# Two thirds of the adaLN weight blocks move into the mixer loop, and modulation is computed as columns

## The diff under test

Only the first four blocks (shift and scale of the mixer) are loaded and computed in the head. The other eight follow inside the mixer loop, one behind each of the tiles 0 to 7, through one buffer that lies where `lng` and `lnb` are loaded later. Each block is now multiplied the other way round: 128x128 pieces of the weights are the stationary operand and the conditioning vector is the moving one, 32 matmuls of one column, which gives modulation columns directly. Gates are broadcast by four fp32 matmuls of a matrix of ones with a diagonal matrix. The folding of `w_out` moves to the tiles 2 to 9, and the three small `mod2` operations go behind the loop. The scheduler's model gets one DMA time line per issuing engine in place of a common one.

```diff
-        dma_free = [0.0]
+        dma_free = {}
...
-                tstart = max(issue_end, dma_free[0])
-                dma_free[0] = tstart + o.nbytes / dma_bw
-                o.t_end = dma_free[0] + dma_lat
+                tstart = max(issue_end, dma_free.get(e, 0.0))
+                dma_free[e] = tstart + o.nbytes / dma_bw
+                o.t_end = dma_free[e] + dma_lat
...
+    A.off = _sv - 2 * D * 4
+    adab_late = A.alloc([8, 512], BF16, "adab_late")
...
-    ada_order = [0, 1, 2, 3, 6, 7, 8, 9, 4, 5, 10, 11]
+    ada_order = [0, 1, 2, 3, 4, 5, 6, 7, 8, 9, 10, 11]
...
+    def ada_buf(ai):
+        if ai < NADB:
+            return adab[ai], "adab%d:" % ai
+        return adab_late, "adab_late:"
...
     for ai in range(NADB):
         issue_ada_dma(ai)
-    issue_win(2)
...
-                ins = e.matmul(ps[b][0:1, :], lhsT=sc_bf[:, kc:kc + 1], rhs=adab[ab][:, kc, :], start=(kc == 0), stop=(kc == 7))
...
+    issue_win(100)
+    def ada_block(ai):
+            blk = ada_order[ai]
+            abuf, akey = ada_buf(ai)
+            late = ai >= NADB
+            b = (ai % 2) if not late else 4
+            if late:
+                issue_ada_dma(ai)
+
+            def mm_ada(e, abuf=abuf, b=b):
                 ins = None
+                for c in range(4):
+                    for kc in range(8):
+                        ins = e.matmul(ps[b][:, c:c + 1], lhsT=abuf[:, kc, c * 128:(c + 1) * 128], rhs=sc_bf[:, kc:kc + 1],
+                                       start=(kc == 0), stop=(kc == 7))
                 return ins
+            P.op("pe", mm_ada, reads=["sc_bf:", akey], writes=["ps%d" % b], dur=2.2)
...
+                P.op("dve", (lambda e, c0=c0, a0=a0, b=b, plus1=plus1: e.scalar_tensor_tensor(
+                    out=modT[:, c0:c0 + 4], in0=ps[b][:, 0:4], scalar=plus1, in1=abT[:, a0:a0 + 4], op0=ALU.add, op1=ALU.add)),
...
+                gb = 3 if not late else 7
...
+                for c in range(4):
+                    db = c % 2
+                    P.op("dve", (lambda e, c=c, db=db: e.tensor_scalar(out=dg[db], in0=identf, scalar1=gcol[:, c:c + 1], scalar2=None, op0=ALU.mult)),
+                         reads=["gcol:", "identf:"], writes=["dg%d:" % db], dur=0.3)
+                    P.op("pe", (lambda e, c=c, db=db, gb=gb: e.matmul(ps[gb][:, c * 128:(c + 1) * 128], lhsT=one_f, rhs=dg[db], start=True, stop=True)),
+                         reads=["dg%d:" % db, "one_f:"], writes=["ps%d" % gb], dur=0.3)
...
+    for ai in range(NADB):
+        ada_block(ai)
...
     for tb in range(NB):
         x_load(tb)
-        for kc in range(8):
-            if kc * NB // 8 == tb:
-                wout_fold(kc)
         for dc in range(8):
-            x_transpose(tb, dc, ([7, 5, 6, 4][dc % 4] if tb == 0 else (4 if dc % 2 == 0 else 7)))
+            x_transpose(tb, dc, ([7, 5, 3, 4][dc % 4] if tb == 0 else (4 if dc % 2 == 0 else 7)))
         for t in range(4):
             tile(tb * 4 + t)
             conv(tb, t)
+            if NADB + tb * 4 + t < NAB:
+                ada_block(NADB + tb * 4 + t)
+            if 2 <= tb * 4 + t < 10 and NT >= 10:
+                wout_fold(tb * 4 + t - 2)
```

More of the change, by code:

```diff
@@ L360, in build @@
     modT = A.alloc([32], F32, "modT")
+    gcol = A.alloc([4], F32, "gcol")
+    dg = [A.alloc([128], F32, "dg%d" % i) for i in range(2)]
     lnT = A.alloc([16], F32, "lnT")
@@ L366, in build @@
     lnb = A.alloc([D], F32, "lnb")
+    _sv = A.off
+    A.off = _sv - 2 * D * 4
+    adab_late = A.alloc([8, 512], BF16, "adab_late")
+    assert A.off <= _sv
+    A.off = _sv
     Z0 = A.off
@@ L406, in build @@
     adab = [A.alloc([8, 512], BF16, "adab%d" % i) for i in range(NADB)]
-    mrow = [A.alloc([512], F32, "mrow%d" % i) for i in range(2)]
     A.off = ZB
@@ L446, in build @@
     P.dma(sp, lambda e: e.dma_start(out=lnT[:, 8:16], in_=ln1bT_d), writes=["lnT:b"])
-    P.dma(sp, lambda e: e.dma_start(out=G_m, in_=adabg_d[0:1, :].partition_broadcast(128)[:, 0, :]), writes=["Gm:"])
-    P.dma(sp, lambda e: e.dma_start(out=G_f, in_=adabg_d[1:2, :].partition_broadcast(128)[:, 0, :]), writes=["Gf:"])
     P.dma(sp, lambda e: e.dma_start(out=identb, in_=identb_d), writes=["identb:"])
@@ L471, in issue_win @@
                 win_issued[0] += 1
+    def ada_buf(ai):
+        if ai < NADB:
+            return adab[ai], "adab%d:" % ai
+        return adab_late, "adab_late:"
     def issue_ada_dma(ai):
         blk = ada_order[ai]
-        ab = ai % NADB
-        P.dma("pool", (lambda e, blk=blk, ab=ab: e.dma_start(out=adab[ab], in_=adaw_v[:, :, blk * 512:(blk + 1) * 512])),
-              writes=["adab%d:" % ab], nbytes=2 * 1024 * 1024)
+        buf, key = ada_buf(ai)
+        P.dma("pool", (lambda e, blk=blk, buf=buf: e.dma_start(out=buf, in_=adaw_v[:, :, blk * 512:(blk + 1) * 512])),
+              writes=[key], nbytes=2 * 1024 * 1024)
@@ L505, in mm_vec @@
-                return ins
[L506 to L527, removed]
@@ L528, in build @@
-    P.op("dve", lambda e: e.tensor_tensor(out=mod2[:, 8:16], in0=mod2[:, 8:16], in1=modT[:, 16:24], op=ALU.add),
-         reads=["mod2:b", "modT:b"], writes=["mod2:b"], dur=0.1)
+                for c in range(4):
+                    for kc in range(8):
+                        ins = e.matmul(ps[b][:, c:c + 1], lhsT=abuf[:, kc, c * 128:(c + 1) * 128], rhs=sc_bf[:, kc:kc + 1],
+                                       start=(kc == 0), stop=(kc == 7))
+                return ins
+            P.op("pe", mm_ada, reads=["sc_bf:", akey], writes=["ps%d" % b], dur=2.2)
@@ new lines, in ada_block @@
+            a0 = blk * 4
+            if blk in vec_col:
+                c0 = vec_col[blk]
+                plus1 = 1.0 if blk in (2, 3, 8, 9) else 0.0
+                P.op("dve", (lambda e, c0=c0, a0=a0, b=b, plus1=plus1: e.scalar_tensor_tensor(
+                    out=modT[:, c0:c0 + 4], in0=ps[b][:, 0:4], scalar=plus1, in1=abT[:, a0:a0 + 4], op0=ALU.add, op1=ALU.add)),
+                    reads=["abT:"], writes=["ps%d" % b, "modT:%d" % blk], dur=0.15)
+            else:
+                G, gkey, half = gate_dst[blk]
+                gb = 3 if not late else 7
+                P.op("dve", (lambda e, a0=a0, b=b: e.tensor_tensor(out=gcol, in0=ps[b][:, 0:4], in1=abT[:, a0:a0 + 4], op=ALU.add)),
+                     reads=["abT:"], writes=["ps%d" % b, "gcol:"], dur=0.15)
+                for c in range(4):
[4 more added lines that the diff above has]
+                         reads=["dg%d:" % db, "one_f:"], writes=["ps%d" % gb], dur=0.3)
+                P.op("dve", (lambda e, G=G, half=half, gb=gb: e.tensor_copy(out=G[:, half * 512:(half + 1) * 512], in_=ps[gb])),
+                     writes=["ps%d" % gb, gkey + "%d" % half], dur=0.7)
@@ L531, in build @@
+    for ai in range(NADB):
+        ada_block(ai)
+    MODT = ["modT:%d" % b_ for b_ in (0, 1, 2, 3)]
+    MODF = ["modT:%d" % b_ for b_ in (6, 7, 8, 9)]
     P.op("dve", lambda e: e.memset(U32, 0.0), writes=["U32:"], dur=0.7)
@@ L690, in wout_fold @@
         P.op("pool", lambda e: e.tensor_tensor(out=wout[:, kc, :], in0=wstage, in1=G_m, op=ALU.mult),
-             reads=["wstage:", "Gm:"], writes=["wout:%d" % kc], dur=c_pool(1024))
+             reads=["wstage:", "Gm:0", "Gm:1"], writes=["wout:%d" % kc], dur=c_pool(1024))
     for tb in range(NB):
         x_load(tb)
-        for kc in range(8):
-            if kc * NB // 8 == tb:
-                wout_fold(kc)
         for dc in range(8):
-            x_transpose(tb, dc, ([7, 5, 6, 4][dc % 4] if tb == 0 else (4 if dc % 2 == 0 else 7)))
+            x_transpose(tb, dc, ([7, 5, 3, 4][dc % 4] if tb == 0 else (4 if dc % 2 == 0 else 7)))
         for t in range(4):
@@ L702, in build @@
             conv(tb, t)
+            if NADB + tb * 4 + t < NAB:
+                ada_block(NADB + tb * 4 + t)
+            if 2 <= tb * 4 + t < 10 and NT >= 10:
+                wout_fold(tb * 4 + t - 2)
+    if NT < 10:
+        for kc in range(8):
+            wout_fold(kc)
     P.dma(sp, lambda e: e.dma_start(out=lng, in_=ln1g_d.partition_broadcast(128)[:, 0, :]), writes=["lng:"])
     P.dma(sp, lambda e: e.dma_start(out=lnb, in_=ln1b_d.partition_broadcast(128)[:, 0, :]), writes=["lnb:"])
+    P.op("dve", lambda e: e.tensor_tensor(out=mod2[:, 0:8], in0=lnT[:, 0:8], in1=modT[:, 24:32], op=ALU.mult),
+         reads=["lnT:g"] + MODF, writes=["mod2:s"], dur=0.1)
+    P.op("dve", lambda e: e.tensor_tensor(out=mod2[:, 8:16], in0=lnT[:, 8:16], in1=modT[:, 24:32], op=ALU.mult),
+         reads=["lnT:b"] + MODF, writes=["mod2:b"], dur=0.1)
+    P.op("dve", lambda e: e.tensor_tensor(out=mod2[:, 8:16], in0=mod2[:, 8:16], in1=modT[:, 16:24], op=ALU.add),
+         reads=["mod2:b"] + MODF, writes=["mod2:b"], dur=0.1)
     def ln_tile(n, L_, xnx, xkey, dst, dst_key, affine=True):
@@ L790, in build @@
             P.op("pool", (lambda e, fi=fi, wsb=wsb: e.tensor_tensor(out=wd_s[:, fi, :], in0=wst3[wsb], in1=G_f, op=ALU.mult)),
```

(2 more changed lines are left out.)

## The program it belongs to

```python
# D_MODEL = 1024, BATCH = 8, SEQ = 2048, DEPTH = 1, D_FF = 2816
sc = jax.nn.silu(c)
mod = sc @ ada_w[layer] + ada_b[layer]            # 6 x 1024 values per sequence
shift_m, scale_m, gate_m, shift_f, scale_f, gate_f = [
    m[:, None, :] for m in jnp.split(mod, N_MOD, axis=-1)]
h = x * (1.0 + scale_m) + shift_m
mix = _hybrid_mixer(h, w_in[layer], conv_w[layer], w_out[layer])   # short conv + retention
x = _layernorm(DN_ALPHA * x + gate_m * mix, ln1_g[layer], ln1_b[layer])
h = x * (1.0 + scale_f) + shift_f
ff = _swiglu(h, w_gate[layer], w_up[layer], w_down[layer])
x = _layernorm(DN_ALPHA * x + gate_f * ff, ln2_g[layer], ln2_b[layer])
```

## The kernel as it stood

| what | value |
|---|---|
| time, median of 2 runs | 1052.62 us (1041.14 and 1064.1) |
| profiled execution, its own time | 1041.34 us |
| its span on the slowest core (core 6) | 1039.4 us |
| spans of the 8 cores | 1027.1 to 1039.4 us |
| mean granted TensorE clock, core 6 | 0.914 of full speed |
| PE / DVE / POOL / ACT busy | 81% / 42% / 30% / 22% of the span |

### One profiled run, no edit

How to read it: one execution, slowest core, us unless ns; L and a number is a source line. 1 busy time by engine, 2 the same in 40 slices (tenths; PEclk the granted TensorE clock), 3 DMA queues, 4 the chain that set the end, 5 groups by cost and what they waited for, 6 DMA issues and landing times.

```text
span 1039.3 us, 12224 instructions; the slowest of 8 cores (1027.1 to 1039.4 us)
## 1 busy us (share of the span) xinstructions
PE 844.8 (81%) x4128; PEld 401.7 (39%) x4128; DVE 440.6 (42%) x771; ACT 229.2 (22%) x357; POOL 315.6 (30%) x273
## 2 busy tenths in 40 slices
PE   1410768989989899778775999999999999999970
PEld 0100314444544544334432444444444444344430
DVE  0000011875757756457894111332112332135795
ACT  0000003243352532225640111000111001112221
POOL 4000102531221231213596711003411002644455
PEclk9955657998999999989997999999999999999995
DMA  9999994413140111354324544201743324965122
GB/s 183 154 158 158 159 203 139 130 59 112 62 142 31 62 61 52 62 141 103 122 82 101 61 42 41 21 1 42 141 40 32 30 21 41 162 63 100 61 87 116
DMA packets 95837, 93.01 MB, mean 89 GB/s; under 512 B 63136, under 2 KB 82848, under 8 KB 95776
## 3 DMA queue, kind: packets, MB, share of 16 engines
q0 software_dynamic: 80080, 35.13, 29.3%
q1 hardware_dynamic: 15696, 57.10, 16.7%
HBM read 118.96 MB, written 8.39 MB: 123 GB/s over the span
## 4 chain that ended last, share of the span: by engine, by line
PE 68%; DMA 9%; DVE 8%; issue 5%; another core or an unknown queue 5%; ACT 3%; POOL 1%; POOLq 0%; DVEq 0%; ACTq 0%; SPq 0%
PE ps L807 30%; PE ps L828 13%; PE ps L590 9%; DMA arena<-ada_w 7%; PE ps L559 7%; PE ps L738 4%; PE ps L490 2%; DVE arena L745 1%; DMA arena<-x 1%; DVE arena L725 1%; DVE arena L712 1%; PE ps L549 1%; DVE arena L771 1%; ACT arena L552 1%
## 5 line engine op out<-in xcount | busy, mean ns | idle before, releaser
L807 PE MATMUL ps<-arena 128*128 128x512 bf16 x1408 | 310.9, 383 | 17.4 <-DVE arena L816 15.0
L807 PEld LDWEIGHTS ps<-arena 128*128 128x128 bf16 x1408 | 138.6, 99 | 187.4 <-issue 24.6
L828 PE MATMUL ps<-arena 128*128 128x512 bf16 x704 | 154.4, 379 | 3.4 <-DVE arena L816 3.4
L816 DVE TENSOR_TENSOR arena<-ps,arena 128x512 bf16<-128x512 f32 x88 | 56.7, 686 | 218.6 <-ACT arena L814 217.0
L814 ACT ACTIVATE arena<-ps 128x512 f32<-128x512 f32 x88 | 47.8, 595 | 356.0 <-PE ps L807 356.0
L590 PE MATMUL ps<-arena 128*128 128x512 bf16 x512 | 116.9, 383 | 5.0 <-ACT arena L552 5.0
L490 PE MATMUL ps<-arena 128*1 128x512 bf16 x96 | 41.4, 609 | 92.3 <-DMA arena<-ada_w 92.1
L828 PEld LDWEIGHTS ps<-arena 128*128 128x128 bf16 x704 | 68.8, 98 | 86.8 <-issue 3.9
L793 POOL DMA_DIRECT2D arena<-w_gate x29 | 26.4, 910 | 213.9 <-PE ps L807 200.6
L559 PE MATMUL ps<-arena 128*128 128x512 bf16 x384 | 88.9, 379 | 0.5 <-DVE arena L581 0.5
L790 POOL TENSOR_TENSOR arena<-arena 128x1024 bf16<-128x1024 f32 x22 | 58.2, 2655 | 74.0 <-PE ps L828 60.7
(11 more groups left out here) (78 smaller groups left out, 831.9 us busy)
## 6 DMA issues: line engine op xcount, KB each, us to landing
arena<-x SPq DMA_DIRECT2D x32, 512.0 KB, 4.6
arena<-ada_w POOLq DMA_DIRECT2D x12, 1024.0 KB, 36.8
arena<-rope SPq DMA_DIRECT2D x16, 768.0 KB, 4.2
arena<-w_down SPq DMA_DIRECT2D x22, 512.0 KB, 3.9
out<-arena SPq DMA_DIRECT2D x16, 512.0 KB, 2.6
arena<-w_gate POOLq DMA_DIRECT2D x29, 256.0 KB, 4.4
arena<-w_up POOLq DMA_DIRECT2D x29, 256.0 KB, 5.4
arena<-w_in POOLq DMA_DIRECT2D x7, 1024.0 KB, 69.8
```

The costliest lines, as they stand in the source:

```text
L807: ins = e.matmul(ps[pb + gu * 2 + b], lhsT=wgu[wb][:, gu, kc, :], rhs=h2T[:, kc, t0:t0 + 512], start=(kc == 0), stop=(kc == 7))
L816: P.op("dve", (lambda e, b=b, t0=t0: e.tensor_tensor(out=aT[:, fi, t0:t0 + 512], in0=ps[pb + 2 + b], in1=sgate[sb_][:, b * 512:(b + 1) * 5 ...
L828: ins = e.matmul(ps[pb + half], lhsT=aT[:, fi, n * 128:(n + 1) * 128], rhs=wd_s[:, fi, half * 512:(half + 1) * 512], start=(fi == 0), stop ...
```

## On the chip

New time over old: 0.9563, so faster.

The changed kernel takes 996.95 us (median of 11 executions), the kernel before 1042.55 us (median of 10). The ratio is 0.9563, with a 95% interval of 0.9544 to 0.9583: 4.4% faster. The profiled execution took 998.89 us, with a span of 997.0 us on core 7, the slowest; the eight cores span 982.2 to 997.0 us.

The account below looks back on a forecast made before the run. The prediction took weight transfers through one queue to bound the kernel ahead of the mixer, and TensorE to bound the mixer. Its sum was 1041 - 75 + 30 - 3 = 993 us, 8 times in 10 between 970 and 1018 us.

Parts of the forecast that it names:

- 75 us off the head: Ahead of the mixer: eleven blocks queued instead of 19, about 7.9 us each, so projections start at about 93 us, not 168.
- 30 us of TensorE work moved into the mixer: In the mixer: eight late blocks at 3.2 us, 25 us in all, plus 4.5 us for four gate blocks, all counted.
- Small stalls paid for by the foldings: In the mixer: about 5 us of buffer and bank stalls, offset by output-weight folding leaving tile 0's normalisation path (8.39 us).
- The strongest way to the other side: In the mixer: TensorE stands about 11 us at each of 8 late blocks sharing one buffer, 88 us back, about 1084 us.

## Afterwards

### Why the prediction was right, and where its terms were not

**The main cause.** Eight of the twelve modulation blocks no longer stand between the start and the mixer, and they cost TensorE little where they went. The first tile projection starts 76.4 us earlier (169.0 to 92.6 us, means of the eight cores), 51.1 us of that are left at the first FFN matmul (525.8 to 474.7 us), and 46.3 us at the end (1034.7 to 988.4 us). Both halves of the change are needed for it: with all twelve blocks left in the head, in column form, two executions took 1037.2 and 1041.4 us, hardly a gain (3.9 us as a mean of the cores); with the blocks deferred but each computed as a row, as before, the kernel took 1021.8 us, about 19 us less than before; both together 997 us. The scheduler's new DMA model is no part of the gain: with the old one an execution took 995.9 us.

**The terms, as means of the cores.** The forecast was 75 us gained ahead of the mixer, 30 us of TensorE work added in it, 3 us gained from stalls against foldings, nothing behind: 48 us in all. Measured were 76.4 us gained, TensorE 8.7 us busier and 16.5 us idler between the first tile projection and the FFN, and 4.7 us lost in the FFN: 46.3 us in all. The sum held because a term that was too large stood where two that were missing belonged, and that is luck.

**75 us off the head: the size right, partly by luck.** The prediction reckoned 7.9 us a block and eleven blocks ahead of the mixer, so a start at 93 us in place of 168 us; 92.6 us was measured. The mechanism, blocks taken out of the queue, is as it said. But the first tile projection did not wait for eleven blocks. A late block was issued ahead of five of the seven projection blocks, and the block that the first projection needed was the tenth of the queue, landed at 93.4 us on core 7: 9.1 us a block from the 2.7 us at which the first wait begins. Fewer blocks at a higher price gave the same start. The eleventh and the twelfth landed at 100.5 and 109.5 us, and TensorE waited for the last one until 109.6 us. With that late block issued only behind the last projection block, nothing was gained (988.9 us against 988.2 us without, both with the foldings of `w_out` held behind tiles 7 to 14).

**30 us of TensorE work moved into the mixer: mis-sized.** The prediction priced 32 one-column matmuls at the mean duration of one weight load, 99 ns, hence 3.2 us a block. In the trace 32 of them pass in 0.94 us. On core 7 the seven blocks behind the first tile projection cost 6.69 us and their three gates 4.39 us: 11.1 us; with the eighth, computed ahead of it, 13.4 us in place of 30. The Trainium skill, page "TensorE: Matmul & The Clock Gate", section "LDWEIGHTS (loading the stationary operand)", gives the time of a weight load in nanoseconds as its columns over 1.2, by estimate 107 ns for 128 columns. The single load in the trace of the changed kernel agrees (105 ns), but the stream of them does not cost that: 29 ns a pair. The gates were priced a little too low: 281 ns was read from the transposes of x, one record each; a gate's fp32 matmul stands in the trace as two records (24 for the twelve matmuls of three gates) and took 366 ns.

**Small stalls paid for by the foldings: wrong.** The prediction held that 5 us of stalls would be offset by 8 us, as folding of `w_out` no longer stood ahead of tile 0's normalisation. Instead TensorE stood idle 16.5 us longer (13.4 to 19.4 us on the eight cores), most of it early: from tile 0 to tile 4 it was idle for 18.4 us, 6.7 us before. The foldings stayed in GpSimd's order among the first tiles, each behind a transfer (26.3 us of waiting between 93.5 and 205 us on core 7). With the foldings held behind tiles 7 to 14 this idle time fell to 12.0 us and the kernel took 988.2 us, 7 to 9 us less, although that edit makes the output projection wait in turn. So about half of the additional early idle time (6.4 of 11.7 us) goes to the foldings' order. Waits for a late block and for projection blocks are part of the rest (5.0 and 2.6 us on core 7 up to 205 us); it was not separated further.

**What the prediction did not have: slower matmuls.** On core 7, between the first tile projection and the FFN, the granted clock fell from 0.98 to 0.92 of full speed; it was lower where TensorE stood idle more (0.88 from 93.5 to 205 us, TensorE busy for 90.3 of 111.5 us; 0.96 from 205 to 406 us, busy for 181.6 of 201.0 us; 0.89 from 406 to 482.5 us, busy for 60.0 of 76.5 us). The same 512 tile projections were busy 121.3 us in place of 116.5, and the 256 matmuls of the output projection 66.3 in place of 60.3. The convolution's matmuls took 247 ns each in place of 232 (88.91 us for 384 before, 83.05 us for 336 after). That is 4.8 + 6.0 + 5.2, about 16 us. Core 7 is the extreme: the same three groups took 3 to 9 us more on the other seven cores (clock 0.94 to 0.96, before 0.96 to 0.98). About 11 us of convolution work had been done before the first tile projection, which nearly pays for the late blocks.

**Nor the loss in the FFN.** The FFN takes 4.7 us more (513.7 in place of 508.9 us, means of the cores); by the pages of the profile TensorE waits there 20.3 us for VectorE ahead of the gate and up projections, 15.0 us before. With the scheduler's old DMA model and all else as in the change it takes 507.6 us, so the loss comes with the order that the new model makes; ahead of the FFN that order is 4.1 us the shorter one (381.8 against 385.9 us, cores 2 to 7). How the order leads to the waits was not followed.

**The strongest way to the other side did not happen.** It was that TensorE would stand for a whole transfer at each late block, 88 us in all. On core 7 it waited 7.3 us for the first late block, ahead of the first tile projection, and 5.0 us for one more behind it; on the eight cores 6.9 to 13.0 us in all. Elsewhere other work stands between a block's issue and its use.

### What to carry to other kernels

Ask of every load ahead of the first useful work which consumer needs it first; a block that is needed later should be neither in the queue nor in the dependences of the first. But moving work out of a stage bound by transfers into one bound by TensorE makes its TensorE cost count for the first time: here the form of the matmul was worth about 4 us in the head and 25 us in the loop. Price a stream of small matmuls by the length of a run of them in the timeline, not by the mean duration of one. And look at all cores before a loss is put down to a cause: core 7 alone put 16 us down to a slower clock, where the other seven show 3 to 9 us.

### What the runs showed of the hardware

Weight loads of 128x128 bf16 with a one-column matmul behind each run at 29 ns a pair (32 in 0.94 us; 0.99 us in the head), though each load shows about 100 ns and each matmul 163 to 165 ns: durations of overlapping instructions do not add up. Loads of 1 MB as landed, cast from fp32 and issued from GpSimd on all eight cores at once, landed 7.3 us apart in the kernel before (18 intervals from 21.7 to 153.9 us, core 6) and 8.3 us apart in the changed kernel, where the x tokens came beside them (11 intervals from 18.7 to 109.5 us, core 7).
